# Local attention of the new tokens as steps inside the even projection's tiles, and the gate spreads in one stage

**Profile.** The page is one execution under the profiler, slowest core; times in us unless marked ns, Lnnn a source line. Parts: engine busy times, 40 slices in busy tenths (PEclk is TensorE's granted clock), DMA queues, the critical chain, the costliest instruction groups (busy, mean ns, idle before and its releaser), DMA issues. The chain is left out here.

```text
span 1891.4 us, 31488 instructions
## 1 busy us (share of the span) xinstructions
PE 1731.5 (92%) x13521; PEld 1631.4 (86%) x13521; DVE 823.9 (44%) x1251; ACT 621.2 (33%) x1071; POOL 590.7 (31%) x268
## 2 busy tenths in 40 slices
PE   6999888997999999999999997766998899999998
PEld 5988557995999999999998887554997899999998
DVE  4776275534522111135974433658564622121211
ACT  3344203542433222232422221235444433132312
POOL 1322001530444444443432221001442244444442
PEclk9999577998999999999999889768998999999999
DMA  4221122453433333332322211354354233333332
GB/s 118 70 79 46 42 24 65 119 169 110 117 91 100 90 90 90 96 95 71 97 75 62 56 45 38 89 141 110 95 184 134 61 97 90 91 98 91 90 90 90
DMA packets 294588, 170.64 MB, mean 90 GB/s; under 512 B 18863, under 2 KB 281183, under 8 KB 294298
## 3 DMA queue, kind: packets, MB, share of 16 engines
q1 hardware_dynamic: 253016, 123.85, 23.7%
q10 hardware_dynamic: 41434, 44.79, 7.9%
HBM read 155.91 MB, written 13.84 MB: 90 GB/s over the span
## 5 line engine op out<-in xcount | busy, mean ns | idle before, releaser
L464 POOL TENSOR_TENSOR w_lo<-w_raw,w_hi 128x1024 fp32r<-128x1024 f32 (+2 forms) x264 | 590.5, 2237 | 1283.6 <-ACT w_hi L453 1283.5
L453 ACT ACTIVATE w_hi<-w_raw 128x1024 fp32r<-128x1024 f32 (+2 forms) x264 | 254.5, 964 | 865.4 <-PE banks L392 808.2
L392 PE MATMUL banks<-xn_hi,w_hi 128*128 128x264 f32 (+2 forms) x1920 | 487.6, 291 | 2.8 <-DVE x L667 2.0
L392 PE MATMUL banks<-xn_lo,w_hi 128*128 128x264 f32 (+2 forms) x1920 | 477.9, 285 | 0.0
L392 PEld LDWEIGHTS banks<-xn_hi,w_hi 128*128 128x128 f32 (+1 forms) x1920 | 365.5, 190 | 9.6 <-issue 5.5
L392 PEld LDWEIGHTS banks<-xn_lo,w_hi 128*128 128x128 f32 (+1 forms) x1920 | 365.5, 190 | 1.4
L392 PE MATMUL banks<-xn_hi,w_lo 128*128 128x264 f32 (+2 forms) x1920 | 269.3, 285 | 2.4 <-POOL w_lo L464 2.4
L392 PEld LDWEIGHTS banks<-xn_hi,w_lo 128*128 128x128 f32 (+1 forms) x1920 | 242.7, 188 | 8.4 <-issue 3.8
L392 PE MATMUL banks<-hid_hi,w_hi 128*128 128x256 f32 (+1 forms) x1024 | 249.3, 284 | 0.0
L392 PE MATMUL banks<-hid_lo,w_hi 128*128 128x256 f32 (+1 forms) x1024 | 249.1, 283 | 0.0
L516 DVE TENSOR_TENSOR x<-banks,x 128x520 f32<-128x520 f32 x104 | 72.5, 697 | 341.3 <-PE banks L392 341.3
(11 more groups left out here) (490 smaller groups left out, 2431.6 us busy)
## 6 DMA issues: line engine op xcount, KB each, us to landing
w_raw<-in_ffn_w SPq DMA_DIRECT2D x128, 512.0 KB, 4.0
w_raw<-in_odd_w_in SPq DMA_DIRECT2D x36, 512.0 KB, 3.8
kc<-in_cache_mem_k ACTq DMA_DIRECT2D x16, 512.0 KB, 8.4
vc<-in_cache_mem_v ACTq DMA_DIRECT2D x16, 512.0 KB, 7.4
w_raw<-in_even_w_in SPq DMA_DIRECT2D x14, 512.0 KB, 3.8
w_raw<-in_odd_w_out SPq DMA_DIRECT2D x24, 256.0 KB, 2.8
w_raw<-in_mem_wk SPq DMA_DIRECT2D x8, 512.0 KB, 3.8
w_raw<-in_mem_wq SPq DMA_DIRECT2D x8, 512.0 KB, 4.0
```

The lines of the kernel that those rows point to most:

```text
L392: last = pe.matmul(out, (lo if part == "lo_hi" else hi)[:, kk, 0:m], (rl if part == "hi_lo" else rh)[:, row, c0:c1], start=kk == 0 and par ...
L453: act.activation(k.w_hi[n % RING][:, 0:t["nk"], 0:t["m"]], k.w_raw[n % RING][:, 0:t["nk"], 0:t["m"]], ACT.Copy).then_inc(k.w_hi_ready.s, 1)
L464: pool.tensor_tensor(k.w_lo[n % RING][:, view[0], view[1]], k.w_raw[n % RING][:, view[0], view[1]], k.w_hi[n % RING][:, view[0], view[1]]. ...
```

**Old kernel.**

- time, median of 3 runs: 1888.58 us (1886.63 to 1896.49)
- profiled execution: its own time: 1893.18 us
- its span in the trace: 1891.4 us
- busy: PE: 1731.5 us (92%)
- busy: PE weight load: 1631.4 us (86%)
- busy: DVE, ACT, POOL: 823.9, 621.2, 590.7 us
- SwaSample and even_spread in the trace: 196.3 to 232.4 us

**Computes.**

```python
def swa_step(q, k, v, buf_k, buf_v, sinks):      # 8 new tokens
    kk = jnp.concatenate([buf_k, k], axis=1)
    vv = jnp.concatenate([buf_v, v], axis=1)
    scores = jnp.einsum('btkgd,bskd->bkgts', qg, kk) * (SW_HEAD_DIM ** -0.5)
    p = sink_probs(scores, valid, sink)
    o = jnp.einsum('bkgts,bskd->btkgd', p, vv)
...
def mlstm_chunked(...):                          # one chunk of 128 tokens
    w = jnp.exp(jnp.where(causal, logw, -jnp.inf))
    sqk = jnp.einsum('bhtd,bhsd->bhts', qc, kc) * w
    num = carry_scale[..., None] * jnp.einsum('bhtd,bhde->bhte', qc, c) + jnp.einsum('bhts,bhse->bhte', sqk, vc)
    den = carry_scale * jnp.einsum('bhtd,bhd->bht', qc, n) + jnp.sum(sqk, axis=-1)
    h = num / jnp.maximum(jnp.abs(den), jnp.exp(-m_t))[..., None]
```

**Change tried.** SwaSample stops being a stage. Its two cache loads are issued behind tile 1, its queries are placed behind tile 8, and its five steps go into tiles 9 to 13, each at place 6 of its tile on TensorE, in PSUM banks 4 and 5, which the prompt's attention uses too; the prompt's scores of the next units wait until those banks have been read. The one-hot spreads of the gates and the four small spreads become one stage, EvenSpread, which has no fence at its end: MlstmPrompt waits for the parts it reads. The small spread of the columns now comes first, the scales last.

```diff
-    even_turns(k, tiles, SwaPrompt(k, tiles, 8, qk.rope))
+    prompt = SwaPrompt(k, tiles, 8, qk.rope)
+    prompt.sample = SwaSample(k, tiles, prompt)
+    even_turns(k, tiles, prompt)
...
+        if u == 4:
+            follow(tiles, t - 1, lambda dve, n: self.sample.dve_probs(dve))
         if u:
             follow(tiles, t - 1, lambda dve, n: self.dve_probs(dve, u - 1), lambda act, n: self.act_turned(act, u - 1))
             inside(tiles, t, 4, lambda pe: self.pe_turn(pe, u - 1))
@@ -1086,6 +1090,7 @@
         if u < units:
             inside(tiles, t, 0, lambda pe: self.pe_scores(pe, u))
             follow(tiles, t - 1, lambda dve, n: self.dve_max(dve, u), lambda act, n: self.act_exps(act, u))
+        self.sample.unit(tiles, t, u)
...
+        if u in self.bank_read:
+            sig, count = self.bank_read[u]
+            pe.wait_ge(sig.s, count)
...
-class SwaSample(Stage):
+class SwaSample:
...
+        self.q_ready, self.copied, self.pturn = k.sample_signals
+        prompt.bank_read = {2: (self.kt_ready, 1), 3: (self.copied, 1), 4: (self.max_ready, 1), 5: (self.pt_ready, 1),
+                            6: (self.copied, 2)}
+        follow(tiles, 1, None, lambda act, n: self.act_load(act))
+        follow(tiles, 8, lambda dve, n: self.dve_queries(dve))
+    def unit(self, tiles, t, u):
+        steps = {1: (self.pe_turn_keys, None, self.act_keys), 2: (self.pe_scores, self.dve_scores, None),
+                 3: (self.pe_rows, self.dve_max, self.act_exps), 4: (self.pe_turn_probs, self.dve_turned, None),
+                 5: (self.pe_values, self.dve_out, None)}
+        if u in steps:
+            pe, dve, act = steps[u]
+            inside(tiles, t, 6, lambda eng: self.pe_step(eng, u, pe))
+            if dve:
+                follow(tiles, t - 1, lambda eng, n: dve(eng))
+            if act:
+                follow(tiles, t - 1, None, lambda eng, n: act(eng))
...
+    def pe_step(self, pe, u, step):
+        pe.wait_ge(self.prompt.masked.s, u + 1)
+        step(pe)
...
+    def pe_turn_keys(self, pe):
+        k, ps = self.k, self.k.ps
+        pe.wait_ge(self.here.s, 32)
+        for b in range(8):
+            last = pe.transpose(ps[:, 4 + b // 4, (b % 4) * P:(b % 4) * P + P], self.kc[:, b, :], k.c("ident"))
+        last.then_inc(self.kturn.s, 1)
+    def act_keys(self, act):
+        act.wait_ge(self.kturn.s, 1)
+        for i in range(2):
+            ins = act.activation(self.kt[:, 4 * i:4 * i + 4, :], blocks(self.k.ps[:, 4 + i, :]), ACT.Copy)
+        ins.then_inc(self.kt_ready.s, 1)
...
+class EvenSpread(Stage):
     def __init__(self, k):
         super().__init__(k)
+        self.open_end = True
...
+        self.columns = Spread(k, "even_spread", items)
...
+        self.weights = Beside(k, 0, [([((0, SEQ), k.onehot(h, 4), k.g_a[:, 0:SEQ], 0)], mask(h)) for h in range(4)],
+                              range(4, 8))
+        self.scales = Beside(k, 1, [(k.pair(j, 4, (0, SEQ), k.g_cs[:, 0:SEQ]), copy(k.cs[:, j, 0:SEQ])) for j in range(2)]
+                             + [([((0, SEQ), k.onehot(h, 4), k.g_em[:, 0:SEQ], 0)], copy(k.em[:, h, 0:SEQ]))
+                                for h in range(4)], range(4, 8))
+    def pe(self, pe):
+        self.columns.pe(pe)
+        for i in range(4):
+            self.weights.pe(pe, i)
+        for i in range(6):
+            if i < 4:
+                pe.wait_ge(self.weights.free.s, self.weights.base + i + 1)
+            self.scales.pe(pe, i)
+    def dve(self, dve):
+        self.columns.dve(dve)
+        for i in range(4):
+            self.weights.take(dve, i)
+    def act(self, act):
+        for i in range(6):
+            self.scales.take(act, i)
...
 # MlstmPrompt.act, before the exponentials
+        act.wait_ge(self.spread.weights.free.s, self.spread.weights.base + 4)
...
 # MlstmPrompt.pe
+        pe.wait_ge(self.spread.columns.free.s, self.spread.columns.base + 4)
         self.pe_scores(pe, 0)
...
             if n:
                 pe.wait_ge(self.state.s, n)
+            else:
+                pe.wait_ge(self.spread.scales.free.s, self.spread.scales.base + 6)
...
 # MlstmPrompt.dve
+        k.dve_link(dve.tensor_copy(k.mv_split[0], k.mv_s[:, :]))
+        dve.tensor_tensor(k.mv_split[1], k.mv_s[:, :], k.mv_split[0].bitcast(F32), ALU.subtract)
+        dve.wait_ge(self.spread.scales.free.s, self.spread.scales.base + 2)
         for j in range(2):
             dve.tensor_tensor(k.qs_view[:, j, :], p[:, E_MQ + j, 0:SEQ], k.cs[:, j, 0:SEQ], ALU.mult)
-        k.dve_link(dve.tensor_copy(k.mv_split[0], k.mv_s[:, :]))
-        dve.tensor_tensor(k.mv_split[1], k.mv_s[:, :], k.mv_split[0].bitcast(F32), ALU.subtract)
...
+            if n == 0:
+                dve.wait_ge(self.spread.scales.free.s, self.spread.scales.base + 6)
...
-    s += [SwaSample(k), even_spread(k)]
+    spread = EvenSpread(k)
...
-    s += [MlstmPrompt(k), MlstmSample(k)]
+    s += [spread, MlstmPrompt(k, spread), MlstmSample(k)]
```

More of the change, by code:

```diff
@@ L1063, in __init__ @@
         self.k, self.first, self.rope = k, first, rope
+        self.bank_read = {}
         k.big.reset(20 * TOK * 4)
@@ L1068, in __init__ @@
         k.small.reset(k.even_kept)
-        kept = k.big.at
+        k.even_big = k.big.at
         self.s = [k.big(f"swa_s{i}", [P, 4, 2 * P]) for i in range(2)]
-        k.big.reset(kept)
         self.pt = k.small("swa_pt", [P, 2, 4, P])
@@ L1182, in act_turned, with __init__ @@
         ins.then_inc(self.pt_ready.s, 1)
-class SwaSample(Stage):
[L1188 to L1205, removed]
+class SwaSample:
+    def __init__(self, k, tiles, prompt):
+        self.k, self.prompt = k, prompt
+        self.kc, self.vc, self.kt = (k.big(f"swas_{n}", [P, 8, P]) for n in ("kc", "vc", "kt"))
+        k.small.reset(NORM_AT + 640)
         self.qz = k.small("swas_q", [P, 8, 2, 4])
@@ L1214, in __init__ @@
             k.counter(f"swas_{n}") for n in ("here", "kturn", "kt", "scores", "rows", "max", "exps", "probs", "pt", "pv"))
-        self.q_ready, self.st_ready, self.pturn = k.sample_signals
-    def act(self, act):
-        k, ps = self.k, self.k.ps
+        self.q_ready, self.copied, self.pturn = k.sample_signals
+        prompt.bank_read = {2: (self.kt_ready, 1), 3: (self.copied, 1), 4: (self.max_ready, 1), 5: (self.pt_ready, 1),
+                            6: (self.copied, 2)}
+        follow(tiles, 1, None, lambda act, n: self.act_load(act))
@@ L1219, in act, with act_load @@
+    def pe_step(self, pe, u, step):
+        pe.wait_ge(self.prompt.masked.s, u + 1)
+        step(pe)
+    def act_load(self, act):
         for t, name in ((self.kc, "k"), (self.vc, "v")):
-            act.dma_start(t[:, :, :], k.A[f"cache_swa_{name}"][0].rearrange("b s h d -> s b (h d)"))\
+            act.dma_start(t[:, :, :], self.k.A[f"cache_swa_{name}"][0].rearrange("b s h d -> s b (h d)"))\
                .then_inc(self.here.s, 16)
-        act.wait_ge(self.kturn.s, 1)
-        for i in range(2):
-            ins = act.activation(self.kt[:, 4 * i:4 * i + 4, :], blocks(ps[:, i, :]), ACT.Copy)
@@ L1225, in act @@
[L1225 to L1261, removed]
@@ L1263, in dve, with spread, new, dve_queries @@
-    def dve(self, dve):
-        k, ps, p = self.k, self.k.ps, self.k.proj
+    def spread(self, t):
+        return t[:, :].rearrange("p (b h) -> p b h", b=8)
+    def new(self, c):
+        return self.k.proj[:, c, SEQ:TOK].unsqueeze(2).to_broadcast([P, 8, 8])
+    def dve_queries(self, dve):
+        k, p = self.k, self.k.proj
         k.dve_link(dve.memset(self.qz[:, :, :, :], 0.0))
+        dve.wait_ge(self.prompt.rope.done.s, self.prompt.rope.base + 5)
         for v in range(2):
@@ L1269, in dve, with pe_scores, dve_scores, pe_rows @@
         k.dve_link(ins)
[L1270 to L1275, removed]
-        dve.wait_ge(self.scores.s, 1)
-        dve.tensor_copy(self.own[:, :], ps[0:64, 3, 0:1])
-        dve.tensor_copy(self.st[:, :], ps[:, 2, 0:64]).then_inc(self.st_ready.s, 1)
+        dve.tensor_tensor(self.spread(self.prod), self.qz[:, :, :, :].rearrange("p b v g -> p b (v g)"), self.new(E_SK),
+                          ALU.mult).then_inc(self.q_ready.s, 1)
+    def pe_turn_keys(self, pe):
[9 more added lines that the diff above has]
+        ins.then_inc(self.kt_ready.s, 1)
+    def pe_scores(self, pe):
+        k, ps = self.k, self.k.ps
+        pe.wait_ge(self.q_ready.s, 1)
+        for b in range(8):
+            pe.matmul(ps[:, 4, 8 * b:8 * b + 8], self.kt[:, b, :], self.qz[:, b, :, :], start=True, stop=True)
+        pe.matmul(ps[0:64, 5, 0:1], self.prod[:, :], k.c("ones")[:, 0:1], start=True, stop=True)\
+          .then_inc(self.scores.s, 1)
+    def dve_scores(self, dve):
+        ps = self.k.ps
+        dve.wait_ge(self.scores.s, 1)
+        dve.tensor_copy(self.own[:, :], ps[0:64, 5, 0:1])
+        dve.tensor_copy(self.st[:, :], ps[:, 4, 0:64]).then_inc(self.copied.s, 1)
+    def pe_rows(self, pe):
+        k = self.k
```

(72 more changed lines are left out.)

**Effect.** Change in run time: -0.38%.

| | before | changed |
|---|---|---|
| median of 9 runs each | 1891.56 us (1886.63 to 1896.49) | 1882.35 us (1877.61 to 1886.79) |
| ratio of the times | | 0.9962, 95% interval 0.9949 to 0.9975 |
| span of the profiled execution | 1891.4 us | 1882.4 us |
| granted clock of TensorE over the span | 0.939 | 0.945 |

The account below looks back on a forecast made before the run. The prediction took TensorE to bound the kernel on both sides, at two clocks. 13 us leaving the former stage less 8 us given back made a gain of 5 us, so 1883.5 us, range 1876 to 1890.

Parts of the forecast that it names:

- The former stage runs at half clock, the tiles at full clock, and TensorE bounds both: TensorE busy 38.71 of 40 us at clock 1.00 in the projection's tiles, 21.30 of 24 us at 0.50 in the former stage.
- The former stage loses 13 us: From 203.5 to 227.5 us only the scales' spreads, 7.19 and 3.68 us, stay; 13.1 us go, counted as 13.
- the two vanished fences: Two fences vanish, under 1 us each; largely given back by mLSTM exponentials queuing behind ScalarE's last scale copy and DMA issues.
- The products cost 5.5 to 6 us in the tiles: The new tokens' products, about 11 us at half clock, take 5.5 to 6 us at full clock in the projection's tiles.
- The queries, placed by VectorE ahead of the prompt's probabilities behind tile 8, show in full with 0.8 us: Behind tile 8, some 0.8 us of small VectorE instructions placing the queries shows in full, as TensorE already waits for VectorE.
- The scores of unit 2 wait 0.5 us for ScalarE's copy of the turned keys: In the tiles, unit 2's scores wait for ScalarE's copy of the turned keys, perhaps 0.5 us.
- The new tokens' probabilities ahead of unit 3's show with 0.8 us: In the tiles, the new tokens' probabilities ahead of unit 3's, some 0.8 us of small VectorE instructions, show in full.
- TensorE already waits 0.43 us per unit: In the projection's tiles before the change, TensorE waits 0.43 us per unit for VectorE's probabilities.
- A loss of 2 to 3 us in each of the five tiles, the way to the other side: Units' chain over VectorE and ScalarE, sharing banks 4 and 5, misses its tile each time; adds 12 us, ending near 1892 us.

**Why the prediction was right, and which of its terms were off.**

The main cause of the measured gain of 7.2 us (ratio 0.9962, 0.9949 to 0.9975) is the clock of TensorE at which the new tokens' products run: bare, they cost 10.0 us at half clock and 5.7 us at full clock, which is 4.3 us of the 7.0 us that the traces show. The waits of their chain give 1.3 us (2.5 against 1.2), and merging the stages with fewer fences gives 1.3 us. Running these products bare at the start of the spread stage, no wait between them, took those 9.98 us at a granted clock of 0.50 (1.2 GHz), and that kernel was 4.2 us slower than the changed one; in the projection's tiles, at 1.00 (2.4 GHz), they take about 5.7 us. The place alone does not do it: in the tiles too, eight transposes took 1.97 us at a granted clock of 0.50 and 1.09 us at 1.00. With the attention put back beside the spreads, in the merged stage with no fence at its end, the kernel was as slow as before (ratio 1.0007, 0.9993 to 1.0021). The Trainium skill, in "TensorE: Matmul & The Clock Gate", section "What's actually happening", names the same two levels, 1.2 GHz for an array that has been idle and 2.4 GHz for a busy one. The traces agree on the levels and on the fall: the clock is at 1.00 in the tiles, and behind the 2.9 us of idle time at the projection's end it is at 0.50, in some traces at once and in others within 0.5 us. They do not bear out that a busy TensorE has the full clock: through the spreads of the changed kernel it was busy for 22.28 of 22.28 us at 0.50.

The terms are counted from VectorE's output of tile 1 to the first mLSTM value product, 180.64 us before and 173.67 us changed. The stage is the part behind the projection. Most terms are differences between one kernel and the next, so that their sum has to close; that the products take 5.7 us in the tiles is also read from their own rows (5.70 us).

| term | us | from |
|---|---|---|
| merging, order and fences | -1.3 | stage of 40.06 us in the merged kernel with the attention put back into it, 41.33 us before |
| the attention's products leave the half clock, and 0.3 us of the first small spread with them | -10.3 | stage of 37.53 us with the bare products run at its start, 27.25 us with no attention at all |
| its waits leave with it | -2.5 | 40.06 - 27.25 - 10.28; rows of idle time show 2.0 of it (1.18, 0.37, 0.45) |
| its products at full clock in the tiles | +5.7 | rows of the five steps in the changed kernel, overlaps taken off |
| more waits in the tiles | +1.2 | the projection is 6.91 us longer with the steps than without them, less 5.7; the rows show 0.80 and 0.43 |
| that spread again, which is in part at full clock only in the kernel without the attention | +0.3 | 27.52 - 27.25 |
| sum | -6.9 | measured -6.97 |

The stages begin with up to 0.5 us in which the clock was still at 1.00, in one trace more than in another, so a term of this table is good to about 0.5 us.

Point by point:

- *The former stage runs at half clock, the tiles at full clock, and TensorE bounds both.* Right. It is the heart of the matter, and the experiments show it apart from the waits.
- *The former stage loses 13 us.* Close: 13.8 us. Its words gave the time of the two vanished fences back, but its 24.0 us already held one of them (0.82 us of idle time ahead of the small spreads) and counted it as gone, which was right. The other (0.36 us) went too. The fence that could stand at the merged stage's end is not free either: put back, it cost 0.78 us of the 0.92 us that TensorE idles at it, because ScalarE issues its loads and starts the exponentials that the path waits for behind it.
- *The products cost 5.5 to 6 us in the tiles.* Right, about 5.7.
- *The queries, placed by VectorE ahead of the prompt's probabilities behind tile 8, show in full with 0.8 us.* Wrong. They cost nothing: VectorE did them from 98.58 to 99.37 us and then still stood idle 0.77 us for ScalarE's exponentials. This is the step of the prediction that failed: small instructions were priced as if VectorE were the last to arrive at that place, and there it is ScalarE.
- *The scores of unit 2 wait 0.5 us for ScalarE's copy of the turned keys.* Wrong. The copy ended at 109.93 us, and TensorE came to unit 2's scores only at 111.41 us, so they found it ready and did not wait.
- *The new tokens' probabilities ahead of unit 3's show with 0.8 us.* Right: TensorE's wait in that tile is 1.23 us where most tiles have 0.43, and with the two steps swapped it is 0.39 us and the projection is 0.83 us shorter. The prediction did not know that one scaling there also waits some 2.2 us for GpSimd (last section); that is paid in either order.
- *TensorE already waits 0.43 us per unit.* Right for five of the eight units of the kernel before; the others waited 3.18, 0 and 1.25 us. The one with no wait is where a cost came that was not foreseen, below.
- *A loss of 2 to 3 us in each of the five tiles, the way to the other side.* Did not happen; the tiles lost 1.2 us in waits together.

So the gain was priced at 5 us and is 7: the stage lost 0.7 us more than forecast, and of the 2.1 us of new waits in the tiles only 0.8 us came, beside 0.4 us that was not forecast. The forecast time of 1883.5 us lies nearer to the measured 1882.35 us than the gain does, and that is luck: it started from a median of 1888.58 us, 1.0 us below the mean of all executions of the kernel before.

One cost was not foreseen. In one tile of the kernel before, TensorE did not wait for the probabilities; in the changed kernel it waits 0.43 us there. These DVE and GpSimd rows are of that tile before, then changed:

```profile
122.14 1.14 DVE L1158 TENSOR_SCALAR swa_s<-swa_s,swa_r 128x256 f32<-128x256 f32 x4
```

```profile
123.28 2.40 POOL L464 TENSOR_TENSOR w_lo<-w_raw,w_hi 128x1024 fp32r<-128x1024 f32 x1 [8.56 <-ACT w_hi L453]
```

```profile
124.56 3.33 DVE L1166 TENSOR_SCALAR swa_s<-swa_s,swa_r 128x256 f32<-128x256 f32 x4
```

```profile
124.55 2.40 POOL L464 TENSOR_TENSOR w_lo<-w_raw,w_hi 128x1024 fp32r<-128x1024 f32 x1 [9.51 <-ACT w_hi L453]
```

Before, GpSimd's split of the next weights came after VectorE's scalings had ended; now both start together. The traces show why the split was late before. It needs ScalarE's high part of the weights, and ScalarE was issuing DMAs until 122.04 us and began that part at 122.15. In the changed kernel the tile is longer by the new tokens' products: the DMAs were issued by 122.36 us, the high part began at 123.42, at the tile's end, and the split met the scalings.

**What to carry to other kernels.**

Price an instruction by the granted clock of the place where it stands: the same products cost 9.98 us in a stage at 0.50 and 5.7 us in tiles at 1.00, so hanging them into the full-clock stage paid here even though TensorE is busy there. Before a small step is charged to the path, look at which engine arrives last at that very place. A fence in front of a chain over other engines is not hidden by that chain when the chain starts behind it: here 0.78 us of its 0.92 us reached the path. When a short difference is read across a change of the clock, count from a point where both kernels run at the same clock: counted from the stage's start, the same fence seemed to cost 0.45 us.

**What the runs showed of the hardware.**

VectorE's scaling (TENSOR_SCALAR) and GpSimd's split do not run side by side. In the changed kernel, a 64x128 scaling that takes 0.27 us alone took 2.45 us when it started 0.08 us after a split of 2.44 us; four 128x256 scalings take 1.14 us alone and 3.3 us beside a split. With the two steps in the other order, the long time moved to the instruction that now met the split. Not every VectorE instruction is held up: one of 128x1024 that reads PSUM took 1.22 us beside a split and 1.21 us without one. This agrees with the Trainium skill, "SBUF — State Buffer", section "SBUF: two separate sides": the port pair that the two engines share is "an exclusive lock"; the instruction that starts first holds it to its end, and the other blocks. In the one tile of the kernel before whose scalings took 1.14 us, ahead of the split, TensorE did not wait for them; in the tiles where they took 3.3 us it waited 0.43 us or more. So this wait comes from GpSimd's 2.4 us.

The clock stayed at 0.50 although PE was busy without a gap: for 22.28 of 22.28 us of small and one-hot spreads with 4 rows (202.75 to 225.03 us, changed kernel), and for 9.98 us of transposes, 8-column scores and values in the kernel that ran them at the stage's start. A busy share of 100% in the profile is thus no sign of full clock; the clock column has to be read beside it.
